# A decoder block with expert retrieval on eight cores: rows of gathered tiles moved between DMA engines through two extra tiles

### What does this kernel compute?

```python
def _peer_chunk(xc, w_peer_q, sub_keys_1, sub_keys_2, expert_u, expert_v):
    ...                                    # per token: 8 heads x 16 experts of 16384, ids eidx, weights g
    u = expert_u[eidx]                     # (tokens, 128, 2048) float32
    h = jnp.einsum('cd,ced->ce', xc, u, preferred_element_type=jnp.float32)
    a = (jax.nn.gelu(h, approximate=False) * g).astype(xc.dtype)
    return jnp.einsum('ce,ced->cd', a, expert_v[eidx])
...
    ffn = _peer(x, ...)
    x = _layer_norm(ALPHA * x + ffn, ln2_g[l], ln2_b[l])
```

### Which lines change?

The partitions are taken as 16 groups of 8, one for each DMA engine: `lane_q` gives the group of a lane from bit 6 and bits 2 to 4 of its number. After `make_posts(2)`, DVE and PE count the skipped lanes of each group over all 64 `v` tiles (`sort_lanes`, `sum_skips`) and compare them with the mean of the groups (`size_moves`). A group with fewer skips than the mean, by more than `SLACK` = 1 row, gives surplus rows away from the four tiles 56 to 59 (`TAIL`, unit 3, k = 8 to 11), and a group with more skips takes up to 16 rows, in two extra gathered tiles (`EXTRA`, `MOVED`), which come behind tile 59 in the order of gathers. `pair_slots` numbers the places that give and those that take, and PE carries expert ids (`move_ids`) and weights (`move_spread`) to the new lanes with 0/1 matrices `match`. Moved places in the four tiles get an index out of bounds and a weight of zero. On PE the five small pieces of this lie ahead of the tiles (2, 1), (2, 3), (2, 5), (2, 7) and (2, 9); `turn_coefs(2)` moves from tile (1, 0) to (1, 6), the four `post` pieces of phase 2 from (1, 4), (1, 6), (1, 8), (1, 10) to (1, 9), (1, 11), (1, 13), (1, 15), and the two `spread_norm` pieces from unit 2 to unit 3. GpSimd waits for the new names (`expert_t_ready`) ahead of tile 56, and PE waits for the new weights (`spread_moved`) there.

```diff
--- before.py
+++ after.py
@@ -97,6 +97,12 @@
 LOT = T // LOTS
 ALONE = 46
 ABSENT = 1 << 20
+TAIL = 4
+SHARE = 8
+SLACK = 1
+EXTRA = 2
+FIRST = TOPK // 2
+SOURCE = PICKED - TOPK + FIRST
 N_EXP = NKEY * NKEY
 
 
@@ -110,6 +116,9 @@
 TWO_PI_B = 1.9340515136718750e-03
 TWO_PI_C = 2 * np.pi - TWO_PI_A - TWO_PI_B
 ROUNDER = 1.5 * 2.0 ** 23
+
+
+MOVED = [("v", UNITS, i) for i in range(EXTRA)]
 
 
 def _tiles():
@@ -120,11 +129,12 @@
     seq = all_u[:ALONE]
     for i in range(PICKED - ALONE):
         seq += [all_v[i], all_u[ALONE + i]]
-    return seq + all_v[PICKED - ALONE:]
+    return seq + all_v[PICKED - ALONE:SOURCE + TAIL] + MOVED + all_v[SOURCE + TAIL:]
 
 
 TILES = _tiles()
 PLACE = {tile: N_W + i for i, tile in enumerate(TILES)}
+USED = {tile: 1 + [t for t in TILES if t[0] == tile[0]].index(tile) for tile in TILES}
 
 
 def build(nc, x_t, pos, weights, exp_u, exp_v, rows_in, row_sel_in, params, consts, own, out):
@@ -298,6 +308,29 @@
+        at[0] = mixer_at
+        diag = fixed("diag", [P, EXTRA, P])
+        spread_x = fixed("spread_x", [P, EXTRA, T])
...
+        match = fixed("match", [P, EXTRA, TAIL, P])
+        moved_id = fixed("moved_id", [P, 3, TAIL])
+        moved_none = fixed("moved_none", [P, EXTRA])
+        expert_t = fixed("expert_t", [P, TAIL + EXTRA], U32)
...
@@ -377,8 +414,8 @@
             m = n - RING
             if m < N_W:
                 return w_used, m + 1
-            kind, unit, k = TILES[m - N_W]
-            return (u_used if kind == "u" else v_used), TOPK * unit + k + 1
+            tile = TILES[m - N_W]
+            return (u_used if tile[0] == "u" else v_used), USED[tile]
 
         @block.sync
         def _(sp):
@@ -415,6 +452,15 @@
             for r in range(2):
                 m = pool.memset(prT[T:P, r, 1, :], 0.0)
             m.then_inc(zeros_ready, 1)
+            def named_v(tile):
+
+                n = TOPK * tile[1] + tile[2]
+                if tile in MOVED:
+                    return expert_t[:, TAIL + tile[2]:TAIL + tile[2] + 1]
+                if SOURCE <= n < SOURCE + TAIL:
+                    return expert_t[:, n - SOURCE:n - SOURCE + 1]
+                return expert_v[:, n:n + 1]
+
             for tile in TILES:
                 kind, unit, k = tile
                 n = PLACE[tile]
@@ -422,6 +468,8 @@
                     pool.wait_ge(expert_ready, unit + 1)
                 elif tile == ("v", 0, 0):
                     pool.wait_ge(expert_v_ready, 1)
+                elif tile == ("v", UNITS - 1, FIRST):
+                    pool.wait_ge(expert_t_ready, 1)
                 pool.wait_ge(*freed(n))
                 if kind == "u":
                     pool.indirect_dma_start(
@@ -429,8 +477,7 @@
                         bass.IndirectOffsetOnAxis(ap=expert[:, unit, k:k + 1], axis=0)).then_inc(gathered[n % RING], 16)
                 else:
                     pool.indirect_dma_start(
-                        ring[n % RING][:, :], None, exp_v,
-                        bass.IndirectOffsetOnAxis(ap=expert_v[:, TOPK * unit + k:TOPK * unit + k + 1], axis=0),
+                        ring[n % RING][:, :], None, exp_v, bass.IndirectOffsetOnAxis(ap=named_v(tile), axis=0),
                         bounds_check=N_EXP - 1, oob_is_err=False).then_inc(gathered[n % RING], 16)
 
 
@@ -802,11 +849,60 @@
                     pe.wait_ge(ln_set, 6)
                 spread_rows(v, (z[:, 0, :], z[:, 1, :]))
 
-            beside = {(0, 0): lambda: turn_coefs(1), (1, 0): lambda: turn_coefs(2),
-                      (2, 4): lambda: spread_norm(V_LN2G), (2, 8): lambda: spread_norm(V_LN2B)}
+            def sum_skips():
+
+                pe.wait_ge(lanes_ready, 1)
+                pe.matmul(tr[:, 0, 0:1], same[:, :], skips[:, :], start=True, stop=True)
+                pe.matmul(tr[:, 0, 1:2], ones[:, :], skips[:, :], start=True, stop=True).then_inc(skips_summed, 1)
+
+            def sum_moves():
+
+                pe.wait_ge(moves_ready, 1)
+                pe.matmul(tr[:, 0, 4:6], ahead[:, :], moves[:, :], start=True, stop=True)
+                pe.matmul(tr[:, 0, 6:7], ones[:, :], moves[:, 1:2], start=True, stop=True).then_inc(moves_summed, 1)
+
+            def spread_diag():
+
+                pe.wait_ge(diag_ready, 1)
+                pe.matmul(tr[:, 1, 0:EXTRA * P], ones[:, :], diag[:].rearrange("p x q -> p (x q)"), start=True, stop=True).then_inc(diag_spread, 1)
+
+            def move_ids():
+
+                pe.wait_ge(match_ready, 1)
+                for x in range(EXTRA):
+                    for i in range(TAIL):
+                        m = pe.matmul(tr[:, 0, 8 + x:9 + x], match[:, x, i, :], moved_id[:, 0, i:i + 1], start=i == 0,
+                                      stop=i == TAIL - 1)
+                m.then_inc(ids_moved, 1)
+
+            def move_spread():
+
+                pe.wait_ge(spread_ready, LOTS * len(PHASES))
+                for x in range(EXTRA):
+                    c = EXTRA * P + T * x
+                    for i in range(TAIL):
+                        m = pe.matmul(tr[:, 1, c:c + T], match[:, x, i, :], spread[:, UNITS - 1, FIRST + i, :],
+                                      start=i == 0, stop=i == TAIL - 1)
+                m.then_inc(spread_read, 1)
+
+            beside = {(0, 0): lambda: turn_coefs(1), (1, 6): lambda: turn_coefs(2),
+                      (3, 2): lambda: spread_norm(V_LN2G), (3, 6): lambda: spread_norm(V_LN2B),
+                      (2, 1): sum_skips, (2, 3): sum_moves, (2, 5): spread_diag, (2, 7): move_ids, (2, 9): move_spread,
+                      (UNITS - 1, FIRST): lambda: pe.wait_ge(spread_moved, 1)}
             for phase in (1, 2):
                 for lot in range(LOTS):
-                    beside[phase - 1, 4 + 2 * lot] = lambda phase=phase, lot=lot: post(phase, lot)
+                    beside[phase - 1, (4 if phase == 1 else 9) + 2 * lot] = lambda phase=phase, lot=lot: post(phase, lot)
+            def outputs(w, stationary, last):
+
+                for b in range(2):
+                    for e in range(2):
+                        c = B * (2 * b + e)
+                        m = pe.matmul(sc[T * e:T * e + T, b, :], stationary, w[:, c:c + B], start=False, stop=last)
+                    if last:
+                        m.then_inc(ffn_done, 1)
+                    elif b == 1:
+                        m.then_inc(v_used, 1)
+
             for unit in range(UNITS):
                 for k in range(TOPK):
                     if (unit, k) in beside:
@@ -814,16 +910,10 @@
                     w = slot(n_v(unit, k))
                     if k == 0:
                         pe.wait_ge(spread_ready, LOTS * min(unit + 1, len(PHASES)))
-                    last = unit == UNITS - 1 and k == TOPK - 1
-                    for b in range(2):
-                        for e in range(2):
-                            c = B * (2 * b + e)
-                            m = pe.matmul(sc[T * e:T * e + T, b, :], spread[:, unit, k, :], w[:, c:c + B],
-                                          start=False, stop=last)
-                        if last:
-                            m.then_inc(ffn_done, 1)
-                        elif b == 1:
-                            m.then_inc(v_used, 1)
+                    outputs(w, spread[:, unit, k, :], unit == UNITS - 1 and k == TOPK - 1)
+                    if (unit, k) == (UNITS - 1, FIRST + TAIL - 1):
+                        for i in range(EXTRA):
+                            outputs(slot(PLACE[MOVED[i]]), spread_x[:, i, :], False)
             norm_mean(2)
 
 
@@ -1404,6 +1494,87 @@
                     dve.scalar_tensor_tensor(out=row, in0=row, scalar=1.0, in1=x2[:].rearrange("p c f -> p (c f)"),
                                              op0=ALU.mult, op1=ALU.mult, accum_out=hid[:, unit, k:k + 1])\
                         .then_inc(u_used, 1)
+
+            tail = slice(SOURCE, SOURCE + TAIL)
+
+            def sort_lanes():
+
+                dve.wait_ge(u_used, PICKED)
+                dve.tensor_copy(lane[:, 0:P], con[:, K_COUNT:K_COUNT + P])
+                link(dve.tensor_scalar(lane[:, P:P + 1], con[:, K_SLOT:K_SLOT + 1], float(CLAIM), None, ALU.subtract))
+                dve.tensor_scalar(lane_hi[:, :], lane[:, :], 6, 3, ALU.logical_shift_right, ALU.logical_shift_left)
+                dve.tensor_scalar(lane_lo[:, :], lane[:, :], 2, 7, ALU.logical_shift_right, ALU.bitwise_and)
+                dve.tensor_scalar(rank_i[:, 0:1], lane[:, P:P + 1], 3, 4, ALU.logical_shift_right, ALU.bitwise_and)
+                link(dve.tensor_scalar(rank_i[:, 1:2], lane[:, P:P + 1], 3, None, ALU.bitwise_and))
+                dve.tensor_tensor(rank[:, :], rank_i[:, 0:1], rank_i[:, 1:2], ALU.add)
+                link(dve.tensor_tensor(lane_q[:, :], lane_hi[:, :], lane_lo[:, :], ALU.add))
+                dve.tensor_scalar(same[:, :], lane_q[:, 0:P], lane_q[:, P:P + 1], None, ALU.is_equal)
```

(98 more changed lines are left out.)

### What did one profiled run look like?

One profiled execution on the slowest core, in us unless ns is written; L12 is line 12 of the kernel. 1 busy time (PEld: TensorE's weight loads), 2 busy tenths in 40 slices (PEclk: granted clock), 3 DMA queues, 4 the chain that ended last, 5 costly groups with the idle time before them and its releaser, 6 DMA issues.

```text
span 724.7 us, 7192 instructions; the slowest of 8 cores (716.7 to 724.7 us)
## 1 busy us (share of the span) xinstructions
PE 531.1 (73%) x2972; PEld 225.5 (31%) x2972; DVE 312.4 (43%) x489; ACT 111.3 (15%) x347; POOL 187.5 (26%) x135
## 2 busy tenths in 40 slices
PE   3699999998787777699865533454877529998664
PEld 0122323343221222155564422251342105532111
DVE  0400299321100000109999999999954350000002
ACT  0000010642010010011346444200000000001000
POOL 0000000000000000004621537477888514355100
PEclk9899999999978888768888655555686759999998
DMA  9999999999999999999999999999999999999981
GB/s 271 318 332 338 340 335 342 333 340 337 342 336 341 345 342 341 342 339 343 331 337 336 335 335 318 335 335 330 327 332 335 331 331 320 329 330 332 335 303 49
DMA packets 27446, 235.58 MB, mean 325 GB/s; under 512 B 5040, under 2 KB 5296, under 8 KB 5844
## 3 DMA queue, kind: packets, MB, share of 16 engines
q0 software_dynamic: 18432, 119.05, 48.9%
q1 hardware_dynamic: 8982, 116.09, 47.5%
HBM read 249.78 MB, written 0.52 MB: 345 GB/s over the span
## 4 chain that ended last, share of the span: by engine, by line
DMA 42%; PE 23%; DVE 19%; issue 6%; POOL 5%; SPq 3%; ACT 2%; DVEq 0%; POOLq 0%
DMA ring<-weights 27%; DMA ring<-exp_v,expert_v 11%; DVE ring L1404 9%; PE z L461 8%; DMA ring<-exp_u,expert 5%; PE sc L821 4%; POOL ring L431 3%; PE sc L717 3%; DVE prod L1136 2%; DVE uc L1137 2%; SPq L389 2%; PE z L777 2%; POOL ring L427 1%; DVE z L1336 1%; PE z L511 1%
## 5 line engine op out<-in xcount | busy, mean ns | idle before, releaser
L821 PE MATMUL sc<-ring,spread 128*64 128x512 f32 x512 | 142.5, 697 | 51.0 <-DMA ring<-exp_v,expert_v 50.9
L427 POOL DMA_INDIRECT ring<-exp_u,expert x64 | 103.9, 1623 | 289.2 <-DVE expert L1291 209.3
L1404 DVE SCALAR_TENSOR_TENSOR ring<-ring,x 128x2048 f32<-128x2048 f32 x64 | 144.5, 2284 | 36.5 <-DMA ring<-exp_u,expert 36.3
L461 PE MATMUL z<-ring,xT 128*64 128x512 f32 x384 | 95.0, 633 | 14.5 <-DMA ring<-weights 14.5
L431 POOL DMA_INDIRECT ring<-exp_v,expert_v x64 | 82.1, 1283 | 78.8 <-PE sc L821 63.7
L821 PEld LDWEIGHTS sc<-ring,spread 128*64 128x64 f32 x512 | 36.8, 152 | 145.6 <-DMA ring<-exp_v,expert_v 86.2
L1214 DVE BATCH_NORM_STATS2 bank_stat<-sc 128x6 f32<-128x512 f32 x2 | 1.4, 698 | 117.5 <-PE sc L821 117.4
L461 PEld LDWEIGHTS z<-ring,xT 128*64 128x64 f32 x384 | 26.7, 143 | 68.2 <-issue 44.7
L461 PE MATMUL z<-ring,mT 128*64 128x512 f32 x128 | 35.5, 704 | 10.7 <-DMA ring<-weights 10.7
L777 PE MATMUL z<-posts,hot_p 128*128 128x16 bf16 (+1 forms) x576 | 39.5, 228 | 4.0 <-DVE posts L1394 4.0
L777 PEld LDWEIGHTS z<-posts,hot_p 128*128 128x128 bf16 x576 | 38.4, 164 | 12.1 <-issue 8.0
(11 more groups left out here) (253 smaller groups left out, 488.9 us busy)
## 6 DMA issues: line engine op xcount, KB each, us to landing
ring<-weights SPq DMA_DIRECT2D x54, 2048.0 KB, 37.9
xT<-x_t SPq DMA_DIRECT2D x1, 1152.0 KB, 14.4
ring<-exp_u,expert POOLq DMA_INDIRECT x64, 16.6
ring<-exp_v,expert_v POOLq DMA_INDIRECT x64, 25.9
out<-y SPq DMA_DIRECT2D x2, 256.0 KB, 2.1
xT<-x_t SPq DMA_DIRECT2D x1, 384.0 KB, 3.6
par<-params SPq DMA_DIRECT2D x1, 272.0 KB, 20.3
con<-consts SPq DMA_DIRECT2D x1, 172.0 KB
```

The source lines that it names most:

```text
L427: pool.indirect_dma_start(ring[n % RING][:, :], None, exp_u, bass.IndirectOffsetOnAxis(ap=expert[:, unit, k:k + 1], axis=0)).then_inc(gath ...
L461: m = pe.matmul(z[T * e:T * e + T, bank, 0:width], stationary(kt), w[:, c:c + width], start=not begun and kt == 0, stop=kt == n_kt - 1)
L821: m = pe.matmul(sc[T * e:T * e + T, b, :], spread[:, unit, k, :], w[:, c:c + B], start=False, stop=last)
L1404: dve.scalar_tensor_tensor(out=row, in0=row, scalar=1.0, in1=x2[:].rearrange("p c f -> p (c f)"), op0=ALU.mult, op1=ALU.mult, accum_out=hi ...
```

### How long did it take before?

| | us |
|---|---|
| median of 3 runs (range) | 721.95 (720.35 to 722.39) |
| time of the profiled execution | 726.53 |
| its span, slowest core (core 3) | 724.7 |
| spans of cores 0 to 7 | 724.5, 720.7, 719.8, 724.7, 723.4, 720.9, 716.7, 721.7 |
| busy: PE, DVE, GpSimd, ACT | 531.1 (73%), 312.4 (43%), 187.5 (26%), 111.3 (15%) |
| moved by DMA per core, mean rate | 235.58 MB, 325 GB/s |

### What did the forecast say?

The prediction took the kernel to be bound by its gathers where the change acts: 5.2 us from removing the DMA tail, less 1 us, gives 4.2 us, from 721.95 to about 718.0 us, range 714.5 to 721.5.

### Faster or slower?

The kernel needs nearly the same time, 0.36% less.

The changed kernel took 718.9 us in the median of 22 runs; the kernel before, in as many runs, 722.08 us. The ratio is 0.9964 (95% interval 0.9949 to 0.9978), so it is faster by 0.36%, or about 2.6 us. In 4 of the 22 executions, the profiled one among them, the cores of one die ran at a lower clock and took up to 729 us; such executions are left out of every ratio and of all medians of single cores, and the traces are read from core 3, whose die was not slowed in any of them. The 18 executions that are left have a median of 718.5 us. Core 3 was the slowest core in the profiled execution of the kernel before and is the slowest in 11 of these 18.

What follows compares the result with a forecast made beforehand.

Steps and rivals of the forecast that it cites:

- unequal speeds: DMA tail: if it comes from unequal engine speeds, not row counts, the gain is smaller; called likelier than 726 us.
- The size of the tail: Core 3's gathers: 7.01 MB after 685 us, at 336 GB/s through at about 705.9 us, 9 us earlier.
- Which core sets the end: End of gathers: a core other than core 3 becomes slowest, so the chip gains 5.2 us, 714.9 to about 709.7.
- PE at the end: Two tiles of 1.96 us and some 3 us added; with 3.6 of 10 us free, PE catches up before the end.
- Cost of the machinery: Taken off the gain: 1 us for one row of slack, rounding and descriptors of two nearly empty tiles.
- Posts and transfers: Later posts cost nothing, transfers staying queued; the contrary case, DMA queues dry for some 8 us, gives 726 us (slower 0.07).

### Why was the prediction right, and which of its steps was not?

**The time.** The forecast was 718.0 us, 4.2 us under the kernel before, in a range of 714.5 to 721.5 us, with faster at 0.78. Measured were 718.9 us, 0.36% under the kernel before; on another chip the gain was 0.25%. The forecast gain was too large: 2.6 us in the main comparison (interval 1.6 to 3.7 us), 1.8 us by the ratio on the other chip.

**The main cause.** The kernel is faster because the DMA engines that had the most rows to fetch at the end were relieved of some. The expert rows that another lane of the core already fetches are skipped, so the 16 DMA engines have unequal numbers of rows. On the slowest core the slowest engine handed in its part of the last tile 12.9 us after the first one, at a rate that thinned out to 20 GB/s, and the end waited for it. Moving its surplus rows to the other engines cut this lag to 5.2 us. That the rows do it, and not the reordering that came with them, is shown on one chip: with all of the change but no row moved, the kernel took 719.87 us beside 717.84 us for the kernel before; with rows moved out of tiles 52 to 55 it took 715.65 us; and with rows moved out of tiles 56 to 59 as in the changed kernel, but half of PE's products left out there, which saved PE no time (19.13 us for 11 tiles with and without them), it took 714.92 us. That the lag comes from the counts is shown too: when every row was fetched, the 16 engines handed in the last tile within 1.8 to 4.1 us of each other on all cores. The prediction left unequal speeds open as a likely reason for a smaller gain; that was not it.

The Trainium skill, page "DMA: Bandwidth & Descriptors", section "The descriptor swizzle", says that each of the 16 engines writes its own 8 partitions in such a transfer to 128 partitions, engine 0 for instance 0 to 3 and 32 to 35. The change groups lanes in that way, and the runs agree: rows moved by these groups brought the lag of core 3 from 16.0 us, with none moved, to about 5 us.

**The size of the tail.** It was forecast that the last landing of the slowest core would come some 4.2 us earlier. In the trace of the changed kernel core 3 landed its last tile at 708.1 us for 714.9 us, 6.9 us earlier, and the other cores of its die landed theirs before it. This part came in larger than forecast, as far as two single executions can tell.

**Which core sets the end.** It was forecast that another core would take over from core 3. In the main comparison that was wrong: core 3 remains the slowest in 11 of 18 executions. On a second chip it was the slowest in 8 of 10, and in 3 of 10 with the giving tiles four tiles earlier, so there the next point is the reason. On a third chip, in the run with half of the products left out, core 3 was the slowest in only one of 9 executions, with the same late burst in its trace; whether this step of the forecast holds depends on the chip.

**PE at the end, the step that failed.** The prediction said that PE catches up later, but before the end, since it had 3.6 of 10 us free. It took the mean arrival of tiles and not their order. The rows are taken from tiles 56 to 59 only, so the slowest engine is as late as ever up to tile 55, and on core 3 tiles 55 to 59 and the two extra ones became complete within 3.3 us. From there PE works through 11 tiles at 1.74 us, 19.13 us without a pause, and ends 4.6 us after the last landing, where it ended 2.0 us after it before the change. So 2.6 us of the 6.9 us that the transfers gave were lost on just the core with the longest tail (and 2.1 us on core 0, where PE ended 4.1 us after the last landing). That 4.3 us were left for the start of the norm, so near the forecast 4.2 us, is luck: a tail that gave more than forecast, and a wait for PE that the sum had put at nothing.

Tile 55 landed at 693.6 us before and at 693.5 us after the change, and the norm started 23.4 us and 19.2 us behind it. PE needs 19.1 us for the 11 tiles from 55 on; with the rows taken so late, these 4.2 us were all that core 3 could gain, however early its last transfer. When the giving tiles were 52 to 55 instead, PE was done 2.0 us after the last landing, and core 3 took 710.5 us instead of 712.5 us in the median beside it. The chains of waits show the mechanism: 88 matmuls in one, 8 in the other.

What the burst costs the whole kernel is not shown. The earlier tiles gave 713.38 us instead of 714.42 us on the second chip, with overlapping intervals. On the third they gave 715.65 us, where late tiles with half of the products left out, at the same pace of PE, gave 714.92 us.

**Cost of the machinery.** One microsecond was set aside for slack, rounding and two nearly empty tiles. Without a moved row the changed kernel was 0.19% above the one before (interval -0.03% to 0.40%), about 1.4 us, and core 3 1.7 us above. The empty tiles take 0.2 us each to land, but PE multiplies them like full ones, and that put off the norm of core 3 by 0.4 us. Where the rest goes was not found.

**Posts and transfers.** The pieces of PE's work that make the weights (the posts) come later in the changed kernel. That this would cost nothing because transfers stay queued was right as far as can be seen: without a moved row the whole of the rest cost 0.19%, in an interval that holds zero. Between tiles 31 and 47 the first engine of core 3 needed 44.9 us before and 38.2 us after the change. Before, GpSimd issued nine gathers at the pace of PE, one every 1.7 us, from 631 to 647 us, once PE had worked off its posts, which is a likely reason, not a tested one. It brought no time, as the slowest engine needed 44.6 and 45.5 us for the same tiles.

### What carries over to other kernels?

Where gathers skip rows, look at how many rows each DMA engine has, and read the lag between the first and the last engine of a tile; a thin tail in the DMA rate at the end is its sign, and evening out the counts removes it. Even them out early enough: a late correction makes many tiles complete at once, and the consumer's time for that burst replaces part of the wait (on core 3; for the whole kernel the loss was within the noise). When work is left out to test whether an engine is the limit, look first in the trace whether its time went down. Time won for the engines that are ahead is worth nothing while the slowest one sets the end.

### What had not been expected of the hardware

- With equal row counts, 16 engines kept within 1.8 to 4.1 us of each other at the end of 750 us on all eight cores; so most of the 12.9 us by which the slowest engine of core 3 lagged in the kernel before is from counts.
- Matmuls with 64 columns of weights each, one for either half of the output's partitions, ran in pairs that start 7 ns apart, one pair every 0.43 us. With one of each pair left out, the same tiles took the same 19.13 us.
- A gather whose 128 rows are all skipped landed 0.2 us behind the one ahead of it, where a full one takes about 2.7 us.
